# The output inputs of a hybrid encoder merge: eight buffers loaded among the projections, and sums of squares one gate job later

### What is the reference?

```python
h = rms_norm(x, norm_g)
qa, ka, va, za, qb, kb, vb, zb, qc, kc, vc, zc, ga, gb, gc = split(h @ w_in)
oa = diff_attention(...)          # rms_norm over each head of 128, times subln_g
ob = neighbourhood_attention(...)
oc = sliding_window_attention(...)
ya = (oa * silu(za)) @ w_proj_a   # the same for b and c
m = sigmoid(ga) * ya + sigmoid(gb) * yb + sigmoid(gc) * yc
y = x + m @ w_out
```

### What was edited?

It does two things in `stage_merge`.

The tiles `xy` become eight, one for each y job. SyncE issues the load of x tile e right behind the weight load of job p12+e, so that the eight loads alternate with the weight loads of p12 to p19; the wait for `normed` stands once, before the first. There is one semaphore for the loads, and VectorE waits once, before its first addition, for all eight. The stores no longer hold up any load.

The sums of squares and the roots move one gate job later: TensorE sums heads 0 and 1 ahead of gate job 2 and heads 2 and 3 ahead of gate job 3, and ScalarE takes the roots of 0 and 1 (with the two squares between) after gate job 1 is taken, the roots of 2 and 3 after gate job 2.

```diff
-        xy = [pool.sb(f"xy{s}", [P, TM]) for s in range(2)]
+        xy = [pool.sb(f"xy{e}", [P, TM]) for e in range(KD)]
...
             for j in range(MERGE_FROM + 5, len(JOBS)):
                 load_w(sp, j)
-            sp.wait_ge(normed, H_A)
-            for e in range(2):
-                load_x(e)
+                if first_p + 12 <= j < first_p + 12 + KD:
+                    e = j - first_p - 12
+                    if e == 0:
+                        sp.wait_ge(normed, H_A)
+                    sp.dma_start(xy[e][:], t["x_own"][e]).then_inc(x_in, 16)
             for e in range(KD):
                 sp.wait_ge(y_added, e + 1)
-                sp.dma_start(t["y"][e], xy[e % 2][:]).then_inc(y_stored[e % 2], 16)
-                if e + 2 < KD:
-                    load_x(e + 2)
+                sp.dma_start(t["y"][e], xy[e][:]).then_inc(y_stored[e % 2], 16)
...
-                if x == 0:
+                if x == 1:
                     take_root(0)
                     square_head(2)
                     take_root(1)
                     square_head(3)
-                elif x == 1:
+                elif x == 2:
                     take_root(2)
                     take_root(3)
...
-                dve.wait_ge(x_in[e % 2], 16 * (e // 2 + 1))
-                dve.tensor_tensor(xy[e % 2][:], acc[j % n_acc][:], xy[e % 2][:], ALU.add).then_inc(y_added, 1)
+                if e == 0:
+                    dve.wait_ge(x_in, 16 * KD)
+                dve.tensor_tensor(xy[e][:], acc[j % n_acc][:], xy[e][:], ALU.add).then_inc(y_added, 1)
...
-                    at = (j - MERGE_FROM - 1) * 2
+                    at = (j - MERGE_FROM - 2) * 2
```

More of the change, by code:

```diff
@@ L1386, in stage_merge @@
         gated, m_high, m_low = pool.sem("gated"), pool.sem("m_high"), pool.sem("m_low")
-        x_in, y_added, y_stored = pool.sems("x_in", 2), pool.sem("y_added"), const["y_stored"]
+        x_in, y_added, y_stored = pool.sem("x_in"), pool.sem("y_added"), const["y_stored"]
         block = ctx.enter_context(nc.Block(no_gpsimd_drain=True))
```

### Where does the old version spend its time?

How to read it: one execution, slowest core, us unless ns; L and a number is a source line. 1 busy time by engine, 2 the same in 40 slices (tenths; PEclk the granted TensorE clock), 3 DMA queues, 4 the chain that set the end, 5 groups by cost and what they waited for, 6 DMA issues and landing times. The chain is left out here.

```text
span 840.6 us, 13172 instructions; the slowest of 8 cores (828.6 to 840.6 us)
## 1 busy us (share of the span) xinstructions
PE 782.6 (93%) x4906; PEld 737.6 (88%) x4906; DVE 480.9 (57%) x896; ACT 406.4 (48%) x795; POOL 302.8 (36%) x170
## 2 busy tenths in 40 slices
PE   5999999999999999996699999888899999999985
PEld 3788789999999999996588988888789998899985
DVE  3556532118878779972777777124445664846721
ACT  4533431034454456543476666444565667773420
POOL 4100032024354356544554443140013332557751
PEclk8999999999999999998899999998999999999998
DMA  6353334123453545559994562099947222325543
GB/s 195 125 166 139 112 86 132 76 91 107 138 150 106 153 140 167 168 196 231 289 219 113 142 157 73 27 263 253 226 135 225 79 76 76 96 82 149 164 138 112
DMA packets 64945, 121.28 MB, mean 144 GB/s; under 512 B 7281, under 2 KB 40305, under 8 KB 63474
## 3 DMA queue, kind: packets, MB, share of 16 engines
q1 hardware_dynamic: 61570, 108.38, 45.9%
q10 hardware_dynamic: 3312, 12.06, 4.9%
HBM read 95.57 MB, written 24.84 MB: 143 GB/s over the span
## 5 line engine op out<-in xcount | busy, mean ns | idle before, releaser
L1049 POOL TENSOR_TENSOR keep_turns<-keep_x,keep_turns 128x1024 fp32r<-128x1024 f32 (+1 forms) x43 | 88.5, 2061 | 163.3 <-ACT keep_turns L1042 163.3
L691 DVE RECIPROCAL qk_qk<-qk_qk 128x416 f32<-128x416 f32 (+4 forms) x47 | 111.0, 2362 | 22.0 <-ACT qk_qk L648 22.0
L526 POOL TENSOR_TENSOR early_lo<-keep_x,early_hi 128x1024 fp32r<-128x1024 f32 x25 | 60.4, 2414 | 72.1 <-ACT early_hi L522 72.1
L612 POOL TENSOR_TENSOR qk_qk_lo<-qk_qk,qk_qk_hi 128x416 fp32r<-128x416 f32 (+4 forms) x47 | 45.3, 963 | 77.0 <-ACT qk_qk_hi L656 77.0
L719 PE MATMUL qk_acc<-keep_turns,early_hi 128*128 128x416 f32 (+2 forms) x208 | 67.4, 324 | 0.9 <-PEq L142 0.9
L720 PE MATMUL qk_acc<-early_kv_lo,early_hi 128*128 128x416 f32 (+2 forms) x208 | 67.3, 324 | 0.0
L721 PE MATMUL qk_acc<-keep_turns,early_lo 128*128 128x416 f32 (+2 forms) x208 | 67.3, 324 | 0.0
L719 PE MATMUL qk_acc<-keep_q_hi,early_hi 128*128 128x352 f32 (+1 forms) x200 | 65.6, 328 | 1.1 <-POOL early_lo L526 1.0
L720 PE MATMUL qk_acc<-keep_q_lo,early_hi 128*128 128x352 f32 (+1 forms) x200 | 65.5, 327 | 0.0
L721 PE MATMUL qk_acc<-keep_q_hi,early_lo 128*128 128x352 f32 (+1 forms) x200 | 65.4, 327 | 0.0
L833 POOL TENSOR_TENSOR aa_prob<-aa_prob,aa_stat 128x2048 f32<-128x2048 f32 (+1 forms) x12 | 43.2, 3600 | 61.0 <-DVE aa_stat L886 61.0
(11 more groups left out here) (205 smaller groups left out, 2169.3 us busy)
## 6 DMA issues: line engine op xcount, KB each, us to landing
keep_x<-in_w_qk SPq DMA_DIRECT2D x25, 512.0 KB, 5.1
keep_turns<-k_a SPq DMA_DIRECT2D x16, 512.0 KB, 7.0
keep_turns<-q SPq DMA_DIRECT2D x92, 88.0 KB, 6.3
keep_x<-in_w_mrg ACTq DMA_DIRECT2D x15, 512.0 KB, 4.2
keep_x<-in_x SPq DMA_DIRECT2D x12, 512.0 KB, 3.7
keep_x<-in_w_mrg SPq DMA_DIRECT2D x12, 512.0 KB, 4.6
keep_near<-in_bias_b SPq DMA_DIRECT2D x15, 320.0 KB, 10.5
v_a<-val_v_out SPq DMA_DIRECT2D x16, 256.0 KB, 2.7
```

Of the source, the lines that this page charges most:

```text
L526: pool_e.tensor_tensor(w_lo[n % n_w], w_raw[n % 2], w_hi[n % n_w].bitcast(F32), ALU.subtract).then_inc(w_low, 1)
L612: pool_e.tensor_tensor(qk_lo[m % 2][:, 0:w], qk[m % 2][:, 0:w], qk_hi[m % 2][:, 0:w].bitcast(F32), ALU.subtract).then_inc(lo_ready, 1)
L691: dve.reciprocal(r[:, 0:w], r[:, 0:w]).then_inc(inv_ready, 1)
L1049: pool_e.tensor_tensor(w_lo[j % n][:, 0:ks, :], raw[j % n][:, 0:ks, :], w_hi[j % n][:, 0:ks, :].bitcast(F32), ALU.subtract).then_inc(w_low, 1)
```

### What were the times without the change?

| | us |
|---|---|
| median of 3 runs | 848.88 |
| lowest and highest run | 842.34, 933.24 |
| profiled execution, device time | 842.39 |
| its span on the slowest core (core 3), first to last instruction | 840.6 |
| spans of the eight cores | 828.6 to 840.6 |
| TensorE busy on core 3 | 782.6 (93%) |
| VectorE, ScalarE, GpSimd busy | 480.9, 406.4, 302.8 |

### What was predicted before the run?

TensorE, busy 93% of the span, was taken as the bound, so its idle time and what follows its last matmul count. Terms -4.3 + 0 + 0 took 842.39 to 838.1 us; range 834.5 to 845.5.

### What happened to the run time?

The kernel needs nearly the same time, 0.46% less.

The changed kernel takes 839.5 us in the median of 21 runs, the kernel before 843.89 in the median of its 21 by now. The ratio is 0.9954, with a 95% interval from 0.9936 to 0.9973: 3.9 us less (2.3 to 5.4), well within the 2% that count as no change, but clear of noise. The prediction was 838.1 us, from a gain of 4.3 on an execution of 842.39; from the median that the kernel before has by now, the same gain gives 839.6. In some executions of either kernel the granted clock was lower on one die or on both and the time longer, up to 933.24 us, and the ratio is that of the others.

What follows compares the result with a forecast made beforehand.

Steps and rivals of the forecast that it cites:

- The tail: Behind TensorE's last matmul: with x already loaded, the last addition follows at once; 4.3 us less.
- The sums: Gate jobs: sums of squares one job later gain 1.0 us and lose it again; term 0, range -1.0 to +2.4.
- the walk: Engine-by-engine timing of the gate jobs on core 3: gate job 9 begins at 746.0 instead of 745.9, after waiting 1.2 us.
- The head start that is kept: Rival, gate jobs: TensorE keeps its 1.0 us lead through gate job 9; -5.3 in all, 837.1 us; chance 0.15.
- The idle time of about 0.8 us ahead of the second sums: Sign, gate jobs: TensorE's wait before the second pair of sums shrinks from 1.41 to about 0.8 us.
- The ring: Projections: x loads among the weight loads into reused buffers cost TensorE nothing; term 0, range 0 to 2.7 us.
- the cover worked out beside it: Projections: a weight load may be 0.6 us late for free, and later by another 1.5 us once.
- The wait for x at y0: Rival, y0: additions still wait for x if its last load takes over 20 us; within other, chance 0.03.
- The starved ring: Rival, projections: x loads delay weight loads, landing 5.6 us, loss 5.1 us, time 843.2 us; chance 0.04.
- The third place: Rival: one more VectorE-GpSimd collision delays gate job 9 by 2.4 us, or loads land at 4.8; 840.5 us; chance 0.18.

Runs made afterwards that it cites:

- the last experiment: Kernel before plus eight x buffers with late loads, sums one job later, high parts of u later, y1's low weights on VectorE: 833.06 us, ratio 0.9908.
- the run with GpSimd waiting: Changed kernel, but GpSimd makes the low weights of y1 only once all eight low parts of m are made: ratio 0.9962.

### Why was the prediction right, and where it was not?

**The tail** was to give 4.3 us, and on the core that ended last the time from the last matmul's start to the last addition's fell from 4.65 to 0.36. The cause named (two buffers, a store and a load in turn) is shown by the late loads with eight buffers: same tail, same time within the interval. The 4.3 was read off two cores that happened to have short tails: the mean of the fourth column fell by 5.4 us, on one core by 7.5, and in other executions another core can end last. In the ratio it came to 3.9.

**The sums** were to come to nothing, by a walk that let TensorE gain 1.0 us and lose it again ahead of gate job 9. The wait ahead of gate job 9 (1.11 us, where the walk had 1.2, though its own times, 744.7 and 746.0, are 1.3 apart), the collisions and the start of gate job 9 came within 0.1 us of the walk on core 1; measured alone it is 0.2 us longer. The head start that is kept, a rival with 0.15, did not occur on any of the eight cores. The idle time of about 0.8 us ahead of the second sums was too much: 0.35 to 0.43 on six cores, and none on the other two, where TensorE came later at the lower clock.

**The ring** was the step that missed. The prediction had the x loads drain before the next weight load at best, and expected weights to land in 2.8 to 3.4 us; they landed in 3.5 in the median of core 1. The term of the sum, 0, held in the execution of the changed kernel: the p jobs took 44.74 us against 44.84. It held because of the cover worked out beside it, not because of the landing time. Over all executions it is not quite nothing. With the early loads of x the p jobs took 44.74, 45.04, 45.82, 44.90 and 44.95 us, without them 44.84, 44.47, 44.52 and 44.39, and TensorE idled for weights within the p jobs on 7 of the 40 cores with early loads and on none of the 32 without. These are single executions; they put the term at some 0.5 us. The kernel was nearer to the edge than forecast: twice the loads already cost 2.7 us.

So there is some luck in how close the 4.3 came. The tail gave more than its term, and the sums and the ring, both put at 0, cost some 0.2 and 0.5 us.

**Rivals.** The wait for x at y0 did not occur. The starved ring did not occur with these loads, and did with four times as many, at 6 us over a run of before. The third place did not open. y0's wait for the low parts of m stood in the trace of before, at 2.42 us, and I had not weighed it, since the change doesn't touch it. It was worth more than the sums.

The Trainium skill ("SBUF — State Buffer", section "SBUF: two separate sides") has it that a VectorE operation with two inputs in SBUF and a GpSimd operation that reads SBUF lock the shared ports against each other, each for its whole instruction. The traces agree: the stretched scaling of head 3 ended 0.37 us behind the end of GpSimd's operation, and VectorE's operations that read PSUM (L1485, 0.52 us at 790.02 beside GpSimd's low part on core 0) did not stretch.

### What carries over to other kernels?

A wait of an engine that isn't the bound is no loss: VectorE's 30 or 17 us for x cost only what lay behind TensorE's last matmul. Look at the last event of each engine, and where a store and a load take turns, ask for buffers first. The place in the queue is a second choice with a price on either side: early, the loads delay others (weights 2.7 to 3.6 us); late, they can hold a bank (up to 0.8 us in the last experiment).

Work that is moved on one engine is worth what its chain passes on to the bound engine, so walk the whole chain, with the weight copies queued behind it. Where VectorE and GpSimd both read SBUF, count their meetings on that walk.

A queue that has room for one more load a round may have none for two: work out the round (landing, high part, low part) against the jobs that cover it.

### What did the runs show of the hardware that was not expected?

A load of 176 KB a job behind each weight load moved the landing of the nine loads of weights concerned from 2.7 to 3.6 us (medians over all cores), two such loads to 4.5 and four to 6.7. In the one-fold case the queue's packets filled the 16 engines to 67 to 75% from 763 to 781 us, before to 47 to 56%, and in the four-fold case to 89% on core 1 from 770 to 800 us. The landing time rises well before the engines are full.

TensorE's idle time of 2.42 us inside y0 was followed by some 3 us at 1.2 GHz on core 0 of the changed kernel (granted clock 0.61 over four us). The same idle time did not always do this. Core 7 of the same execution, behind 2.40 us of idle time (the figure before the DMA share is the granted clock):

```profile
795.00:799.00 4.00, 2.24 (x14) 2.24 (x15) 2.67 (x3) 0.91 (x1) 1.33 (x1) 1.00 0.72 213
```

In the kernel before, the clock fell on four cores (idle 2.42 to 2.91 us, y jobs 34.7 to 35.5 us) and stayed at 1.00 on the other four (2.39 to 2.49 us, 33.1 to 33.6 us). So a part of the column of the y jobs is chance. In the run with GpSimd waiting, idle times of 1.27 us ahead of y1 left the granted clock at 1.00 on two cores, and those of 1.73 and 1.74 us on three cores as well, while one of 1.73 us on core 1 was followed by 0.82 and 0.75 in the stretches from 799 to 803 and from 803 to 807 us.
